# Refill order of the last expert weights, the final norm's weights and the zero scatter in a mixer and MoE step

## The diff under test

Experts 24 to 31 are all loaded in halves now (30 and 31 were). From step 8 on, the refills go by pairs of use: step 8 issues expert 23 alone, and steps 9 to 12 issue (24, 25), (26, 27), (28, 29), (30, 31), first halves of both, then second halves, then both down matrices; all but the first step's halves wait for the whole of pair i's gate and up, where they waited for half of it. The weights of the final norm are no longer loaded to all 128 partitions by a DMA of 512 KB among the loads at the end; a single row of 4 KB is loaded early, TensorE spreads it by a product with a row of ones, and ScalarE copies it to SBUF. The zeros for the last pair's rows are scattered from yb[1], after three gathers, where they went out from the third gather buffer between the second gather and the third.

```diff
@@ -66,7 +66,8 @@
 NPC = NBLK // 2
 SLOTS = 7
 GX = 3
-HALVED = (SLOTS, SLOTS + 1, NE - 2, NE - 1)
+HALVED = (SLOTS, SLOTS + 1, *range(24, NE))
+IN_PAIRS = 8
 RB = 8
 NSMALL = 14
 DX = D + 16
@@ -303,6 +304,7 @@
         xg = [sb(f"xg{i}", [P, DX], at=None if i else zone_v + 2 * SLOT) for i in range(GX)]
         assert place[0] <= zone_h + 4 * NT * DX
         diag = [sb(f"diag{i}", [P, P], at=None if i else zone_v + 2 * SLOT + 4 * DX) for i in range(3)]
+        ones_row = sb("ones_row", [1, P])
 
         gx0 = sb("gx0", [P, KD, P], at=zone_b)
         yb = [sb(f"yb{i}", [P, D]) for i in range(2)]
@@ -539,17 +541,22 @@
             load_gate_up(sp, 6)
             load_down(sp, 6)
             for i in range((NE - SLOTS + 1) // 2):
-                refill = [e for e in (2 * i + SLOTS, 2 * i + SLOTS + 1) if e < NE]
+                refill = (2 * i + SLOTS, 2 * i + SLOTS + 1)
+                if i == IN_PAIRS:
+                    refill = (2 * i + SLOTS,)
+                elif i > IN_PAIRS:
+                    refill = (2 * i + SLOTS - 1, 2 * i + SLOTS)
                 sp.wait_ge(gu_half, i + 1)
-                for e in refill:
-                    if e in HALVED:
+                if i == 0:
+                    for e in refill:
                         load_half(sp, e, 0)
                 sp.wait_ge(gu_full, i + 1)
-                for e in refill:
-                    if e in HALVED:
-                        load_half(sp, e, 1)
-                    else:
-                        load_gate_up(sp, e)
+                for a in range(2):
+                    for e in refill:
+                        if e not in HALVED:
+                            load_gate_up(sp, e, (a,))
+                        elif i or a:
+                            load_half(sp, e, a)
                 sp.wait_ge(dn_full, i + 1)
                 for e in refill:
                     load_down(sp, e)
@@ -559,6 +566,7 @@
                 n = ND if i == NPT else P
                 sp.dma_start(hf[0:n, i, :], rows_d[i * P:i * P + n, 0:D]).then_inc(y2_in[i], 16)
 
+            sp.dma_start(nlb[0:1, :], norm_final.rearrange("(a d) -> a d", a=1)).then_inc(nm_in, 16)
             for i in range(3):
                 load_rows(i)
 
@@ -580,9 +588,6 @@
             sp.wait_ge(moe_done, 1)
             for i in range(NT):
                 n = ND if i == NPT else P
-                if i == 3:
-                    sp.dma_start(nlb[:, :], norm_final.rearrange("(a d) -> a d", a=1).to_broadcast((P, D))
-                                 ).then_inc(nm_in, 16)
                 if i >= 3:
                     load_rows(i)
                 sp.dma_start(y2[i][0:n, :, :], res_d[2 * i * P:2 * (i * P + n), :].rearrange(
@@ -690,8 +695,6 @@
             pool.wait_ge(w_used, G_END)
             pool.wait_ge(rows_out, 16 * NT)
             pool.wait_ge(lg_ready, NT)
-            c(pool.memset(xg[GX - 1][:, 0:D], 0.0))
-            c.sync()
             pool.wait_ge(idx_ready, 1)
 
             def gather(i):
@@ -710,16 +713,17 @@
                     out=res_d, out_offset=bass.IndirectOffsetOnAxis(ap=slotd[:, i:i + 1].bitcast(U32), axis=0),
                     in_=yb[i % 2][:, :], in_offset=None, bounds_check=2 * T - 1, oob_is_err=False).then_inc(y_out[i % 2], 16)
 
-            for i in range(GX - 1):
+            for i in range(GX):
                 gather(i)
+            pool.wait_ge(xinfo_ready, 1)
+            c(pool.memset(yb[1][:, :], 0.0))
+            c.sync()
             pool.indirect_dma_start(
                 out=res_d, out_offset=bass.IndirectOffsetOnAxis(ap=slotd[:, NP - 1:NP].bitcast(U32), axis=0),
-                in_=xg[GX - 1][:, 0:D], in_offset=None, bounds_check=2 * T - 1, oob_is_err=False).then_inc(z_out, 16)
+                in_=yb[1][:, :], in_offset=None, bounds_check=2 * T - 1, oob_is_err=False).then_inc(z_out, 16)
             pool.wait_ge(w_exp, 1)
             pool.iota(iota_t[:, :], pattern=[[1, P]], base=0, channel_multiplier=0,
                       allow_small_or_imprecise_dtypes=True).then_inc(r_const, 1)
-            pool.wait_ge(z_out, 16)
-            gather(GX - 1)
             for i in range(NP - 1):
                 if i + GX < NP:
                     gather(i + GX)
@@ -1048,6 +1052,8 @@
                 act.wait_ge(dn_full, i + 1)
                 if i == 0:
                     act.wait_ge(xinfo_ready, 1)
+                if i == 1:
+                    act.wait_ge(z_out, 16)
                 if i >= 2:
                     act.wait_ge(y_out[i % 2], 16 * (i // 2))
                 if i == NP - 1:
@@ -1083,6 +1089,8 @@
                         act.wait_ge(e_y, j + 1)
                         copy(yb[0][:, :].rearrange("p (a c) -> p a c", a=2), ps[:, 2:4, :]).then_inc(e_yb, 1)
 
+            act.wait_ge(lp_full, 1)
+            copy(nlb[:, :].rearrange("p (a c) -> p a c", a=2), ps[:, UB:UB + 2, :]).then_inc(nm_in, 1)
             for i in range(NT):
                 n = ND if i == NPT else P
                 act.wait_ge(hf_ready, i + 1)
@@ -1625,11 +1633,8 @@
 
                 for t in range(2, NT):
                     n = ND if t == NPT else P
-                    ins = ts(diag[t - 2][0:n, 0:n], ident[0:n, 0:n], wts[0:n, 1, t:t + 1], None, ALU.mult)
-                    if t == NT - 1:
-                        ins.then_inc(hot_last, 1)
-                    else:
-                        c(ins)
+                    c(ts(diag[t - 2][0:n, 0:n], ident[0:n, 0:n], wts[0:n, 1, t:t + 1], None, ALU.mult))
+                dve.memset(ones_row[:, :], 1.0).then_inc(hot_last, 1)
 
             extra_table()
             hidden(0)
@@ -1668,7 +1673,7 @@
             def add_last_pair(i):
 
                 n, b = ND if i == NPT else P, 2 * (i % 4)
-                dve.wait_ge(lp_full, i + 1)
+                dve.wait_ge(lp_full, i + 2)
                 c.sync()
                 hv = hf[0:n, i, :].rearrange("p (a c) -> p a c", a=2)
                 tt(hv, hv, ps[0:n, b:b + 2, :], ALU.add).then_inc(hf_ready, 1)
@@ -1678,7 +1683,7 @@
             add_last_pair(0)
             add_last_pair(1)
             add_rows(3)
-            dve.wait_ge(nm_in, 32)
+            dve.wait_ge(nm_in, 33)
             last_norm(dve, 0)
             add_last_pair(2)
             add_rows(4)
@@ -2126,8 +2131,8 @@
 
             pe.wait_ge(xinfo_ready, 1)
             nx = pe.value_load(xinfo[0:1, XB:XB + 1], min_val=0, max_val=XP)
-            pe.wait_ge(yb_ready, NP)
             with pe.If(nx > 0):
+                pe.wait_ge(yb_ready, NP)
                 with pe.Fori(0, XP) as j:
                     with pe.If(nx > j):
                         pe.wait_ge(e_xg, j * 16 + 16)
@@ -2142,8 +2147,15 @@
                         pe.wait_ge(e_yb, j + 2)
 
             pe.wait_ge(hot_last, 2)
+            pe.wait_ge(nm_in, 32)
+            for o in range(2):
+                ins = mm(ps[:, UB + o, :], ones_row[:, :], nlb[0:1, o * 512:(o + 1) * 512], start=True, stop=True)
+            ins.then_inc(lp_full, 1)
+            pe.wait_ge(yb_ready, NP)
             for t in range(NT):
                 n, b = ND if t == NPT else P, 2 * (t % 4)
+                if t == 3:
+                    pe.wait_ge(nm_in, 33)
                 if t >= 4:
                     pe.wait_ge(hf_ready, t - 3)
                 for o in range(2):
```

## What the kernel has to compute

```python
# hmoe: 4 groups x 8 experts = 32, hidden 256, each token goes to 2 experts
for gi in range(N_GROUPS):
    sl = slice(gi * EXPERTS_PER_GROUP, (gi + 1) * EXPERTS_PER_GROUP)
    hg = jax.nn.silu(jnp.einsum('td,edh->teh', xt, w_gate[sl])) * jnp.einsum('td,edh->teh', xt, w_up[sl])
    y = y + jnp.einsum('teh,ehd->td', hg * combine[:, sl, None], w_down[sl])
...
# trunk
h = h + m
h = h + hmoe(rmsnorm(h, norm_ffn[l]), ...)
return rmsnorm(h, norm_final), ...
```

## The kernel as it stood

| what | before |
|---|---|
| median of 3 runs | 864.4 us (862.49 to 866.25) |
| profiled execution | 865.8 us, span 864.0 us |
| PE (TensorE) busy | 802.9 us, 93% of the span |
| DVE, ACT, POOL busy | 294.6, 258.9, 77.5 us |
| moved by DMA | 175.57 MB, 203 GB/s over the span |
| DMA from slice 29 to slice 36 of 40 | 413 to 421 GB/s |
| in the chain that ended last | PE 79%, DMA 11% |

### One profiled run, no edit

The page is one execution under the profiler, slowest core; times in us unless marked ns, Lnnn a source line. Parts: engine busy times, 40 slices in busy tenths (PEclk is TensorE's granted clock), DMA queues, the critical chain, the costliest instruction groups (busy, mean ns, idle before and its releaser), DMA issues.

```text
span 864.0 us, 12823 instructions
## 1 busy us (share of the span) xinstructions
PE 802.9 (93%) x5376; PEld 641.0 (74%) x5376; DVE 294.6 (34%) x530; ACT 258.9 (30%) x464; POOL 77.5 (9%) x124
## 2 busy tenths in 40 slices
PE   4999999999999999999999999999999997788784
PEld 3998999999998899999999999985433332233221
DVE  6323254666254451221466544134001000000045
ACT  5215553555411133422322211221323222211112
POOL 2000001000203210000000000112111111100002
PEclk9999999999999999999999999988999998989897
DMA  8421313111516443213314249476999999999865
GB/s 239 113 91 49 99 49 98 50 49 50 165 56 203 138 147 98 88 60 97 98 49 167 91 169 398 191 301 240 355 416 421 421 418 421 418 421 418 358 249 171
DMA packets 71703, 175.57 MB, mean 203 GB/s; under 512 B 12322, under 2 KB 49698, under 8 KB 59812
## 3 DMA queue, kind: packets, MB, share of 16 engines
q1 hardware_dynamic: 64660, 156.63, 48.8%
q0 software_dynamic: 6992, 18.21, 5.8%
HBM read 164.32 MB, written 17.90 MB: 211 GB/s over the span
## 4 chain that ended last, share of the span: by engine, by line
PE 79%; DMA 11%; SPq 3%; DVE 3%; issue 2%; ACT 1%; POOL 0%; POOLq 0%; ACTq 0%; DVEq 0%
PE ps L1710 52%; PE ps L2048 9%; DMA wgu<-w_up 7%; PE ps L2066 4%; DMA y<-moe_results 2%; SPq L419 2%; PE ps L2041 1%; PE ps L1820 1%; SPq L434 1%; DMA xg<-moe_rows,slots 1%; PE ps L1968 1%; PE ps L1879 1%; PE ps L1726 1%; PE ps L1728 1%; PE ps L1868 1%
## 5 line engine op out<-in xcount | busy, mean ns | idle before, releaser
L1710 PE MATMUL ps<-xh,wh 128*128 128x288 f32 x832 | 186.1, 299 | 0.2 <-DVE wl L1117 0.2
L1710 PE MATMUL ps<-xl,wh 128*128 128x288 f32 x832 | 183.6, 296 | 0.0
L1710 PE MATMUL ps<-xh,wl 128*128 128x288 f32 x832 | 183.5, 296 | 0.0
L1117 DVE TENSOR_TENSOR wl<-raw,wh 128x2048 fp32r<-128x2048 f32 x36 | 83.0, 2305 | 175.8 <-ACT wh L774 175.7
L2048 PE MATMUL ps<-wgu,gx 128*64 128x512 f32 x512 | 124.6, 644 | 19.1 <-DMA wgu<-w_up 19.1
L1710 PEld LDWEIGHTS ps<-xh,wh 128*128 128x128 f32 x832 | 136.2, 190 | 4.0 <-issue 3.0
L1710 PEld LDWEIGHTS ps<-xh,wl 128*128 128x128 f32 x832 | 136.2, 189 | 0.0
L1710 PEld LDWEIGHTS ps<-xl,wh 128*128 128x128 f32 x832 | 136.2, 189 | 0.0
L2048 PEld LDWEIGHTS ps<-wgu,gx 128*64 128x64 f32 x512 | 41.2, 148 | 99.4 <-issue 99.2
L774 ACT CAST wh<-raw 128x2048 fp32r<-128x2048 f32 x36 | 68.6, 1906 | 53.5 <-PE ps L1710 30.8
L1602 DVE SCALAR_TENSOR_TENSOR hm<-ps,xg,si 128x256 f32<-128x256 f32 x16 | 7.7, 484 | 205.9 <-ACT si L1043 205.9
(11 more groups left out here) (329 smaller groups left out, 1003.9 us busy)
## 6 DMA issues: line engine op xcount, KB each, us to landing
wd<-w_down SPq DMA_DIRECT2D x32, 1024.0 KB, 24.7
wgu<-w_gate SPq DMA_DIRECT2D x28, 1024.0 KB, 20.3
wgu<-w_up SPq DMA_DIRECT2D x28, 1024.0 KB, 25.8
raw<-w_in SPq DMA_DIRECT2D x26, 1024.0 KB, 5.3
raw<-w_gla_out SPq DMA_DIRECT2D x4, 1024.0 KB, 5.1
raw<-w_o SPq DMA_DIRECT2D x4, 1024.0 KB, 5.2
wgu<-w_gate SPq DMA_DIRECT2D x8, 512.0 KB, 10.7
wgu<-w_up SPq DMA_DIRECT2D x8, 512.0 KB, 15.9
```

What stands on the lines that cost most here:

```text
L1117: tt(wl[par][:, :], raw[par][:, :], wh[par][:, :].bitcast(F32), ALU.subtract).then_inc(lo_ready, 1)
L1710: last.append(mm(out, left(a, k), right(b, k, o), start=k == 0 and n == 0, stop=k == k_tiles - 1 and n == 2))
```

## Forecast, written ahead of the run

The prediction took the weight stream to bound the late expert stage but not its end, where the stream's order left TensorE work. 864.4 - 9.3 (order) - 1.3 (broadcast) gives about 854 us, range 849 to 860.

## On the chip

The edit hardly moved the run time (-0.36%).

| | before | after |
|---|---|---|
| median of 13 runs each | 863.98 us | 860.72 us |
| profiled execution's span | 864.0 us | 861.9 us |
| ratio to before | | 0.9964, 95% interval 0.9948 to 0.9981 |

What follows compares the result with a forecast made beforehand.

Steps and rivals of the forecast that it cites:

- TensorE's order: Late expert stage: loading experts 28 and 29 ahead of all of 30 and 31 brings pair 14 forward, 9.3 us in sum.
- pair 13's wait: Gate and up of pair 13 waited 2.42 us for weights; 1 MB gained by the new order removes about that.
- pair 12, for which the prediction took no gain: Late expert stage: no gain counted for pair 12, which may cover what smaller rows cost the stream.
- From TensorE to the end: After pair 14's products: its scatter, which released the final loads, moves up by as much as the 9.3 us sum.
- all but over at 816 us: End of the weight stream: nearly finished at 816 us, while TensorE began pair 15 at 823.53 us.
- The halves' price: Weight stream: what smaller rows cost it may be covered by pair 12's gain, so neither was counted.
- The feared 280 GB/s: Slower case: halves with 4 KB rows run at no more than 280 GB/s, 17 MB take 20 us more, about 873 us.
- The broadcast: Final loads, 15.83 us in the chain: losing the 512 KB broadcast saves an estimated 1.3 us.

## Afterwards

### Why the prediction failed: the DMA engines' tail

**The main cause.** The change brought TensorE forward by 9 us and the kernel by 3.1 us (ratio 0.9964), since the end hangs on the slowest of the 16 DMA engines and not on TensorE's order. The weights, the rows of tiles 0 to 2 behind them (the early loads of rows) and the final loads are one stream in SyncE's queue, and each load is spread over 16 engines. The slowest of them fall further and further behind: of one expert's 1 MB of down weights the last three parts landed 0.3 to 1.5 us behind the thirteenth near 640 us, and 3.6 to 6.7 us behind it near 798 us. (The trace has the landing of each of a load's 16 parts, but does not name the engines; that they are the same ones throughout is inferred.) Of the stream's last load, the rows of tile 2, twelve parts had landed by 821 us and the last landed at 830.0 us. The final loads were issued from 824.5 us on and had to wait behind that tail on the slowest engines. With these early loads of rows, 1.5 MB, taken out of the tail the changed kernel fell by another 4.2 us (ratio 0.9915, interval 0.9887 to 0.9944); the same cut from the kernel before gave 1.5 us, with an interval that reaches to none. The two gains differ by no more than their intervals allow, but the load that holds the end fell from 18.65 us to 15.45 us in the changed kernel and did not fall in the one before (15.83 us and 16.23 us).

A load counts as landed only with its last part: the last part of tile 3's results landed at 845.3 us, and VectorE, which waited for it, went on at 845.35 us. The Trainium skill, "DMA: Bandwidth & Descriptors", section "Why a DMA increments its semaphore by 16 and not by 1", says that the engines of one DMA finish independently and that only the full 16 means that all data landed; the trace agrees, with 11.2 us between the first and last of the 16 landings of one load of rows (818.8 and 830.0 us). The same page of the Trainium skill, section "Latency and other measured facts", says that DMA engines 7 and 15 are usually slower than the others, and ties this, as a best guess, to the descriptor rings of the DMAs that GpSimd issues; here it is SyncE's loads that lag, with GpSimd's gathers and scatters running beside them, and the traces show two to three slow engines without naming them or their cause.

**TensorE's order: the size came out, the terms did not.** The prediction read from the profile that expert 29, queued behind halves of expert 30, left almost two pairs of work behind the weight stream, and that the order by pairs would bring pair 14 forward by 9.3 us: 2.42 us of pair 13's wait, 4.19 us of pair 14's, and 2.7 us that pair 14's products took longer than pair 15's at the lower clock. Pair 14's down product came 8.96 us earlier (820.05 to 811.09 us). But pair 13 now waited 4.57 us (1.71 and 2.86 us, in two halves), pair 14 waited 2.68 us (0.72 and 1.96 us), and its products still took 9.00 us (3.65 and 5.35 us) where they took 9.73 us. Most of the gain was there before: pair 12, for which the prediction took no gain, began 5.65 us earlier and without a wait. Its gate and up before the change and after it:

```profile
772.52 8.78 PE L2048 MATMUL ps<-wgu,gx 128*64 128x512 f32 x32 [2.19 <-DMA wgu<-w_up]
```
```profile
766.87 7.04 PE L2053 MATMUL ps<-wgu,gx 128*64 128x512 f32 x32
```

The order by pairs brought the data forward, as was said; that the sum came within 0.4 us, with each term off, was in good part luck.

**From TensorE to the end: wrong, and this is the step that failed.** The prediction let pair 14's scatter move up by the whole 9.3 us, and the final loads, which it releases, with it, each to take what it took before, less 1.3 us for the broadcast. The scatter went out 8.96 us earlier, but into the stream, and took 7.55 us instead of 3.14 us: half of its 16 parts had landed by 820.3 us, the last at 824.1 us. That gave back 4.4 us. The price stood in the profile before: the kernel's 15 scatters of results took 8.2 us in the median, beside the full stream, and only the last one, on engines almost idle, 3.14 us (DMA issues from 560 to 862 us; the last number is the median in us from issue to landing):

```profile
moe_results<-yb,slotd POOLq DMA_INDIRECT x15, 8.2
```

The load of results that holds the end then took 18.65 us instead of 15.83 us, another 2.8 us, though 512 KB had left its company. In a run without that scatter at all (its rows set to zero early, so that the final loads went out 11 us earlier still) the kernel took as long as before the change (ratio 0.9998, interval 0.9978 to 1.0019): the loads wait in the queue instead of before it. So the late landing of the scatter is a symptom of the tail, not the cause.

Behind this stands a misread row. The prediction took the stream to be all but over at 816 us, from a mean over the engines (157 GB/s and a DMA share of 0.38 in the stretch from 816 to 824 us). In that stretch the share fell from 0.66 to 0.18, which is three engines at work and 13 idle, and these worked on until 828.0 us; a scatter or a load is done only when all 16 are.

**The halves' price: taken as covered, and it was not.** The prediction set what the smaller rows cost the stream against the gain of pair 12 and put both at nothing. The stream from 780 to 800 us moved 407 GB/s with the change and 416 GB/s before it, and the tail's last landing came at 830.0 us instead of 828.0 us. With whole rows and the order by pairs kept, the tail ended at 828.0 us, and the kernel took 858.4 us against 860.7 us for the change as it is (ratio 0.9935 against 0.9964; the intervals, 0.9910 to 0.9960 and 0.9948 to 0.9981, overlap, so the 2.5 us are likely and not certain), even though TensorE ended its last pair 2.9 us later. The feared 280 GB/s, which would have made the kernel slower, was far off.

**The broadcast: as estimated in the trace, and the rest of its part is open.** The estimate was 1.3 us for the broadcast and nothing for the zeros. With the norm's weights and the zeros changed alone, and the old refills, the kernel fell by 4.2 us (ratio 0.9951, interval 0.9933 to 0.9969), as much as with the whole change. The profile of that run shows 1.4 us of the gain at the final loads: 14.76 us instead of 15.83 us, and 0.3 us less issue time. Where the rest comes from is open; the norm's weights and the zeros were not tried apart. The refills and halves alone gave nothing that can be told from none (0.9986, interval 0.9962 to 1.0011). The two runs together make it likely that the measured gain of the change comes from the norm's weights and the zeros and not from the new order; a gain of up to 3.3 us from the order is not ruled out.

### What to carry to other kernels

In this kernel a long stream of loads at the DMA engines' limit ended with the landing of the last part on the slowest engine, not at the point at which the mean rate fell: a DMA share of 0.1 to 0.3 after a full stretch was two to five engines still at work, and what was issued into that tail waited for them. So before an earlier release is counted as a gain, look at what the released transfers queue behind, and take a transfer's price from rows in which the engines are as busy as they will be then (8.2 us for a scatter beside the stream, 3.14 us behind it). Here taking bytes out paid (the part with the broadcast, 1.5 MB of rows), keeping rows whole probably did, and an earlier issue did not. Halves of columns bought an earlier start for TensorE with smaller rows on every DMA engine, and where the stream set the end they gained nothing that was measured.

### What the runs showed of the hardware that was not expected

- The lag of the slowest DMA engines adds up over a saturated stream: the 16 landings of one 1 MB load spread over 2.8 us near 640 us, 8.8 us near 691 us, 13.0 us near 743 us and 17.0 us near 798 us, all in the kernel before.
- Rows of 4 KB seem to cost the slowest engines more than the median one: at the last down weights the eighth part landed at 815.4 us before and at 815.9 us after, the last part at 824.3 us and 826.1 us. Over all eight profiles the last part landed at 824.0 to 826.1 us with halves and at 822.1 to 824.3 us with whole rows.
- Final loads issued 11 us earlier, while the slow engines still worked on the tail, ended later on these engines (tile 3's results at 847.0 us against 845.3 us) and earlier on the others (eighth part at 836.4 us against 838.2 us); the runs do not show why.
